# First stage of a fused two-block kernel: norm factor applied to the products, the key/value latent first, and small products between the convolution's tiles

## The edit

The split of the input no longer waits for the norm: `hn.hi` and `hn.lo` are made of input times gain as the input arrives, and the norm factor (`mix.rs`, one number for each token) is multiplied into each result by VectorE as it is read out of PSUM. The order of the tiles is new, the two small norms get buffers of their own, the key and value products stand between the tiles (`beside`) in banks 6 and 7, the gains and the first weight tile are loaded earlier, and the taps inside `front` go by a table. Their sum is 44, so 80 are left to `mla` and its `per_step` becomes 4.

```diff
+def front_order():
+    order = [("ckv", 0), ("cq", 0), ("cq", 1), ("b", 0), ("a", 0), ("krope", 0), ("b", 1), ("a", 1), ("q", 4), ("q", 5),
+             ("b", 2), ("q", 6), ("q", 7), ("a", 2), ("q", 0), ("q", 1), ("b", 3), ("q", 2), ("q", 3), ("a", 3)]
+    beside = {("b", 2): [("kv", 0)], ("q", 7): [("kv", 1)], ("a", 2): [("kv", 2)], ("q", 1): [("kv", 3)],
+              ("b", 3): [("val", 0), ("val", 1)], ("q", 2): [("val", 2)], ("q", 3): [("val", 3), ("val", 4)]}
+    return order, beside
+
+TAPS = {("a", 0): 4, ("krope", 0): 6, ("b", 1): 6, ("a", 1): 4, ("q", 5): 4, ("b", 2): 3, ("q", 7): 3, ("a", 2): 4,
+        ("q", 1): 3, ("b", 3): 3, ("q", 3): 4}
...
+        beside_mix = (mix.bufs[0], st.sb("next_rs", [P, T1]), rows[:, 0:3, :])
         qn = Norm(st, "qn", ...
-                  bufs=mix.bufs, split=(cqn, lambda j: (slice(None), j)))
+                  bufs=beside_mix, split=(cqn, lambda j: (slice(None), j)))
...
             def _(sp):
+                sp.dma_start(kit.gains[:, :], t["gains"]).then_inc(gains_in, 16)
                 for i in range(DT // 2):
                     sp.dma_start(kit.hT[...]...).then_inc(kit.loaded[i], 16)
-                sp.dma_start(kit.gains[:, :], t["gains"]).then_inc(side, 16)
+                    if i == 1:
+                        lin.ring.load_to(sp, 1)
...
             def _(pe):
                 mix.on_pe(pe)
+                for i, key in enumerate(order):
+                    lin.run(pe, lambda n: n == i)
+                    if key == ("cq", 0):
+                        pe.wait_ge(mix.var, 1)
+                        kn.on_pe(pe)
+                    elif key == ("b", 0):
+                        pe.wait_ge(kn.var, 1)
+                        qn.on_pe(pe)
+                    for kind, c in beside.get(key, ()):
+                        if kind == "kv":
+                            keys(c)
+                        else:
+                            vals(c)
...
             def _(act):
+                mix.squares(act)
+                lin.ring.round_to(act, 2)
+                mix.take_root(act)
+                for key in order:
+                    slot, free = rounding(lin, act, key)
...
+                    elif kind == "b":
+                        act.wait_ge(gate_scaled, c + 1)
+                        act.activation(sig[:, c % 2, :], gates[c], ACT.Sigmoid).then_inc(sig_done, 1)
...
             def _(dve):
+                for j in range(DT + 1):
+                    if j < DT:
+                        dve.wait_ge(kit.loaded[j // 2], 16)
+                        own.step(dve.tensor_scalar(hn.hi[:, j, :], kit.hT[:, j, :], kit.gain("g_mix_norm", j), None, ALU.mult))
+                    if j:
+                        dve.scalar_tensor_tensor(out=hn.lo[:, j - 1, :], in0=kit.hT[:, j - 1, :], ...,
+                                                 op0=ALU.mult, op1=ALU.subtract).then_inc(mix.out, 1)
                 mix.variance(dve)
-                mix.finish(dve, own)
+                dve.reciprocal(mix.rs, mix.rs).then_inc(rs_made, 1)
+                for key in order:
+                    if kind == "ckv":
+                        dve.tensor_tensor(two(ckv[:, :]), slot[:, :, 0:HT], two(mix.rs), ALU.mult).then_inc(ckv_copied, 1)
...
+                    elif kind == "a":
+                        dve.tensor_tensor(two(conv_in[:, c, CK - 1:]), slot[:, :, 0:HT], two(mix.rs), ALU.mult)
+                        dve.tensor_tensor(conv_in[:, c, CK - 1:], conv_in[:, c, CK - 1:], sig[:, c % 2, :], ALU.mult)
...
+                    if key in TAPS:
+                        conv.run(dve, own, TAPS[key], there)
```

More of the change, by code:

```diff
@@ L172, in down @@
         return [w[:, a * P:b * P] for w in rows for a, b in DOWN]
+    front_tiles = {("ckv", 0): t["w_ckv"][:, :], ("krope", 0): t["w_krope"][:, :]}
+    for name, where, n, cols in (("cq", "w_cq", 2, D), ("q", "w_uq", 8, 2 * P)):
+        for c, w in enumerate(pieces(t[where], n, cols)):
+            front_tiles[(name, c)] = w
+    for c, w in enumerate(pieces(t["w_ab"], 2 * CT, D)):
+        front_tiles[("ba"[c % 2], c // 2)] = w
     return [
-        ("front", pieces(t["w_ab"], 2 * CT, D) + pieces(t["w_ckv"], 1, D) + [t["w_krope"][:, :]]
-         + pieces(t["w_cq"], 2, D) + pieces(t["w_uq"], 8, 2 * P)),
+        ("front", [front_tiles[key] for key in front_order()[0]]),
         ("peer", pieces(t["w_out"], DT, D) + pieces(t["peer_wq"], DT, D)
@@ L626, in front @@
         conv_in, conv = out["conv_in"], out["conv"]
+        rows = st.sb("rows", [P, 4, T1])
+        rot, kr = rows[:, 0:2, :], rows[0:ROPE, 3, :]
+        gates = [rows[:, 3 - c % 2, :] for c in range(CT)]
         sig = st.sb("sig", [P, 2, T1])
@@ L633, in front, with two @@
         wkv = st.sb("wkv", [P, HEADS * (NOPE + VH)])
-        rot = st.sb("rot", [P, 2, T1])
-        kr = sig[0:ROPE, 0, :]
-        side = st.sem("side_loaded")
+        gains_in, side = st.sem("gains_loaded"), st.sem("side_loaded")
         def halves(k):
             return [hn.pair(slice(None), k, slice(0, HT)), hn.pair(slice(None), k, slice(HT, T1))]
+        def two(x):
+            return x.rearrange("p (a b) -> p a b", a=2)
         mix = Norm(st, "mix", lambda j: kit.hT[:, j, :], None, DT, T1, EPS1,
-                   lambda j: kit.gain("g_mix_norm", j), ps[:, 6:8, :], 2, need=([kit.loaded[j // 2] for j in range(DT)], lambda j: 16),
-                   split=(hn, lambda j: (slice(None), j)))
+                   lambda j: kit.gain("g_mix_norm", j), ps[:, 6:8, :], 2,
+                   need=([kit.loaded[j // 2] for j in range(DT)], lambda j: 16))
@@ L648, in front @@
                   lambda j: kit.gain("g_kv", 0), ps[:, 6:8, :], 2, need=(st.sem("ckv_copied"), lambda j: 1),
-                  bufs=mix.bufs)
+                  bufs=beside_mix)
         cq_copied, ckv_copied = qn.need[0], kn.need[0]
+        order, beside = front_order()
+        rhs = {"q": lambda k: [cqn.pair(slice(None), k)], "cq": lambda k: [hn.pair(slice(None), k, slice(NMETA, T1))]}
         tiles = []
-        for c in range(CT):
-            tiles.append(tile(("b", c), halves, need=(mix.out, lambda k: k + 1)))
-            tiles.append(tile(("a", c), halves))
@@ L656, in front @@
[L656 to L661, removed]
+        for key in order:
+            if key[0] == "q":
+                tiles.append(tile(key, rhs["q"], ks=2, need=(qn.out, lambda k: k + 1)))
+            else:
+                tiles.append(tile(key, rhs.get(key[0], halves), need=(mix.out, lambda k: k + 1)))
@@ L662, in front @@
         lin = SplitLinear(st, two_bank_slots(ps, 0, 3), tiles, kit.part("front"))
-        n_before_q = lin.index[("q", 0)]
+        rs_made, gate_scaled, unmasked = st.sem("rs_made"), st.sem("gate_scaled"), st.sem("conv_scaled")
         gated = st.sem("gated")
@@ L680, in _ @@
                                  .rearrange("p (j n) -> p j n", j=2)).then_inc(kit.loaded[i], 16)
-                sp.dma_start(kit.gains[:, :], t["gains"]).then_inc(side, 16)
+                    if i == 1:
+                        lin.ring.load_to(sp, 1)
                 lin.ring.load_to(sp, 3)
-                sp.dma_start(kit.ident[:, :], t["c_ident"]).then_inc(side, 16)
-                sp.dma_start(kit.tri[:, :], t["c_tri"]).then_inc(side, 16)
                 sp.dma_start(cos[:, :], t["c_cos"]).then_inc(side, 16)
@@ L687, in _ @@
                 sp.dma_start(wkv[:, :], t["w_ukv"]).then_inc(side, 16)
+                sp.dma_start(kit.ident[:, :], t["c_ident"]).then_inc(side, 16)
+                sp.dma_start(kit.tri[:, :], t["c_tri"]).then_inc(side, 16)
                 lin.ring.load_to(sp, len(tiles) + 3)
@@ L691, in _, with keys @@
             def _(pe):
+                def keys(c):
+                    if c == 0:
+                        pe.wait_ge(kn.out, 1)
+                        pe.wait_ge(qn.var, 1)
+                        pe.wait_ge(side, 80)
+                    else:
+                        pe.wait_ge(kv_free, c)
+                    for half in range(2):
+                        mm = pe.matmul(ps[:, 6 + half, 0:HT], wkv[:, c * P:(c + 1) * P],
+                                       ckv[:, half * HT:(half + 1) * HT], start=True, stop=True)
+                    mm.then_inc(kv_done, 1)
@@ L692, in _, with vals @@
+                def vals(j):
+                    pe.wait_ge(kv_free, HEADS // 2 if j < 2 else HEADS // 2 + j - 1)
+                    lo, m = (NMETA + j * P, P) if j < ST else (0, NMETA)
+                    pe.matmul(ps[0:m, 6 + j % 2, 0:CC], ckv[:, lo:lo + m], wkv[:, HEADS * NOPE:],
+                              start=True, stop=True).then_inc(kv_done, 1)
                 pe.wait_ge(kit.made, 1)
                 mix.on_pe(pe)
-                lin.run(pe, lambda n: n < n_before_q)
-                pe.wait_ge(mix.var, 1)
@@ new lines, in _ @@
+                mix.take_root(act)
+                n_steps = 0
+                for key in order:
+                    kind, c = key
```

(146 more changed lines are left out.)

## The computation

```python
hn = rmsnorm(h, g_mix_norm[l])                 # h: 528 tokens (16 meta + 512) x 1024
z = hn @ w_in[l]                               # a | b | c_q | c_kv | k_rope
# conv_group: a, b are z's first 512 and next 512 columns
h = a * sigmoid(b)
h = causal depthwise conv(h, 31 taps) + conv_b; h = silu(layernorm(h))
# mla_group
q = rmsnorm(c_q, g_q) @ w_uq                   # 8 heads x (64 + 32 rope)
kv = rmsnorm(c_kv, g_kv) @ w_ukv               # 8 heads x (64 key + 64 value)
k_r = rope(k_rope_in)                          # 32 rows, shared by the heads
o = causal attention(q, k, v)

def rmsnorm(x, g):
    return x * rsqrt(mean(x * x) + eps) * g
```

## Baseline

| what | value |
|---|---|
| time, median of 3 (lowest to highest) | 3206.59 us (3206.57 to 3220.64) |
| the profiled execution's own time, and its span | 3196.9 us, 3195.1 us |
| TensorE (PE) busy, whole span | 3023.8 us (95%) |
| VectorE (DVE) busy, whole span | 1826.7 us (57%) |
| ScalarE (ACT) busy, whole span | 987.3 us (31%) |
| GpSimd (POOL) busy, whole span | 830.9 us (26%) |
| mean granted TensorE clock | 0.952 |

### Its profile

The page is one execution under the profiler, slowest core; times in us unless marked ns, Lnnn a source line. Parts: engine busy times, 40 slices in busy tenths (PEclk is TensorE's granted clock), DMA queues, the critical chain, the costliest instruction groups (busy, mean ns, idle before and its releaser), DMA issues. The chain is left out here.

```text
span 3195.1 us, 39315 instructions
## 1 busy us (share of the span) xinstructions
PE 3023.8 (95%) x15120; PEld 2595.6 (81%) x15120; DVE 1826.7 (57%) x3185; ACT 987.3 (31%) x1560; POOL 830.9 (26%) x560
## 2 busy tenths in 40 slices
PE   7688999999999999999999999999988899899998
PEld 7454788989899999999999787888767898778886
DVE  6764479999987377778786663321041255332311
ACT  2334223434343322222222423222221366332221
POOL 3100400000000131111110644444421254444442
PEclk9867999999999999999999999999988698999999
DMA  3100335656566798988995222323231000222332
GB/s 125 32 1 1 102 113 172 209 168 203 175 197 188 255 326 312 314 285 312 309 312 182 92 93 79 102 96 99 88 109 58 9 1 1 68 84 93 100 98 74
DMA packets 192798, 450.10 MB, mean 141 GB/s; under 512 B 15924, under 2 KB 107956, under 8 KB 192356
## 3 DMA queue, kind: packets, MB, share of 16 engines
q1 hardware_dynamic: 174036, 378.37, 36.8%
q0 software_dynamic: 18432, 67.12, 6.0%
q10 hardware_dynamic: 144, 2.10, 0.2%
HBM read 386.11 MB, written 60.82 MB: 140 GB/s over the span
## 5 line engine op out<-in xcount | busy, mean ns | idle before, releaser
L257 ACT ACTIVATE w_hi<-w 128x1024 fp32r<-128x1024 f32 (+2 forms) x489 | 507.2, 1039 | 1328.2 <-PE peer_psum L304 486.8
L267 POOL TENSOR_TENSOR w_lo<-w,w_hi 128x1024 fp32r<-128x1024 f32 (+3 forms) x233 | 543.9, 2347 | 931.5 <-ACT w_hi L257 931.4
L267 DVE TENSOR_TENSOR w_lo<-w,w_hi 128x1024 fp32r<-128x1024 f32 x256 | 313.2, 1224 | 221.9 <-ACT w_hi L257 218.4
L302 PE MATMUL peer_psum<-xn_hi,w_hi 128*128 128x448 f32 x1024 | 381.2, 372 | 1.4 <-DVE w_lo L267 1.4
L302 PE MATMUL peer_psum<-peer_w_hi,w_hi 128*128 128x448 f32 x1024 | 374.8, 366 | 0.7 <-ACT peer_act_out L1435 0.7
L303 PE MATMUL peer_psum<-xn_lo,w_hi 128*128 128x448 f32 x1024 | 375.2, 366 | 0.0
L304 PE MATMUL peer_psum<-xn_hi,w_lo 128*128 128x448 f32 x1024 | 375.0, 366 | 0.0
L304 PE MATMUL peer_psum<-peer_w_hi,w_lo 128*128 128x448 f32 x1024 | 374.0, 365 | 0.0
L303 PE MATMUL peer_psum<-peer_w_lo,w_hi 128*128 128x448 f32 x1024 | 374.0, 365 | 0.0
L1290 POOL DMA_INDIRECT peer_gathered<-in_peer_u,peer_chosen_here x64 | 72.4, 1131 | 877.1 <-DMA peer_gate<-peer_gates_out 625.6
L302 PE MATMUL ffn_psum<-ffn_hn_hi,w_hi 128*128 128x512 f32 x704 | 275.8, 392 | 10.5 <-DVE ffn_hn_lo L563 6.6
(11 more groups left out here) (400 smaller groups left out, 5698.4 us busy)
## 6 DMA issues: line engine op xcount, KB each, us to landing
w<-in_peer_uT SPq DMA_DIRECT2D x128, 512.0 KB, 4.1
w<-in_peer_v SPq DMA_DIRECT2D x128, 512.0 KB, 5.4
w<-in_f_w_gu SPq DMA_DIRECT2D x88, 512.0 KB, 3.7
peer_act<-peer_act_out SPq DMA_DIRECT2D x128, 224.0 KB, 4.3
peer_gate<-peer_gates_out SPq DMA_DIRECT2D x14, 2048.0 KB, 10.1
peer_gates<-peer_gate SPq DMA_DIRECT2D x32, 896.0 KB, 5.6
peer_act_in<-peer_act SPq DMA_DIRECT2D x128, 224.0 KB, 4.0
w<-in_f_w_down SPq DMA_DIRECT2D x32, 512.0 KB, 3.5
```

What stands on the lines that cost most here:

```text
L257: act.activation(self.hi[:, x, 0:c], self.buf[:, x, 0:c], ACT.Copy).then_inc(self.rounded, 1)
L267: eng.tensor_tensor(self.lo[:, x, 0:c], self.buf[:, x, 0:c], self.hi[:, x, 0:c].bitcast(F32), ALU.subtract).then_inc(self.split, 1)
L302: pe.matmul(out, w[0], x[0], start=start, stop=False)
```

## Forecast, written ahead of the run

No engine was taken as always busy; chains with TensorE waiting bound the first 168 us. About 43 us gained there less 18 us given back in the attention, about 25 us net, gave 3181 us, range 3163 to 3197.

## Timing with the edit

New time over old: 0.9962, so close to no change.

The changed kernel took 3196.62 us (median; 3187.43 to 3204.06), the kernel before, in runs beside it, 3209.03 us (3192.86 to 3220.64). The ratio is 0.9962 with a 95% interval of 0.995 to 0.9975: 12.4 us faster by the medians, 8 to 16 us by the interval. About half of the forecast 25 us came.

The account below looks back on a forecast made before the run.

Parts of the forecast that it names:

- The holes of the old order: First stage: TensorE's waits of 10.1 us for the split input, 9.4 and 8.0 around small norms, 14.1 at the end, filled.
- the key and value products' waits: First stage: most of TensorE's waits at the key and value products are hidden, saving 5 us.
- 43 us in the first stage: First stage: all gains together, so that the attention starts near 125 us in place of 168.
- it fits into 125 us, though with little room: VectorE in the first stage: busy 116.2 us, loses about 27 us of taps, gains about 8 us of scaling.
- the first tile's earlier start: Start of the first stage: TensorE starts its tiles about 8 us earlier.
- its own pace: First tile: TensorE runs it at its own pace and not at that of the split, about 5 us.
- the norms: First stage: TensorE loses the holes around the two small norms, about 19 us.
- the tail: End of the first stage: shorter, since the copies are done earlier, about 6 us.
- 18 us given back: Attention steps: four taps each, not two, lengthen them by 18 us, between at least 11 and at most 27.
- The way to the other side: VectorE bounds the first stage, only 25 us gained there, attention pays 27 us; kernel about 3209 us; 0.03 for slower.

## Afterwards

### Why the prediction was right in its direction and twice too large

The kernel became 12.4 us faster (ratio 0.9962, interval 0.995 to 0.9975), where 25 us were forecast. **The main cause of the measured outcome:** the first stage became 28.0 us shorter, since TensorE no longer waits for the first norm and around the two small norms; and the attention behind it became 13.2 us longer, since it took over 40 of the convolution's taps. The traces show 14.7 us net up to the attention's end.

- **The holes of the old order, right but for one term.** It was forecast that the waits ahead of the first tile, around the small norms and at the stage's end would be filled. The first tile started at 17.9 us and not at 24.6, the waits of 9.4 and 8.0 us around the norms are gone, and the wait at the stage's end fell from 14.1 to 9.4 us. With the split put back behind the norm and all else as changed, the attention started 8.9 us later: so much is the early split's. The other 19.1 us come with the new order, the taps moved out, and some 4 us with a split of two VectorE instructions a block in place of three, which no run takes apart further. The term that missed is the key and value products' waits, forecast to save 5 us: their 4.2 us went, but a new wait of 3.7 us for ScalarE's copy of such a product came.
- **43 us in the first stage, wrong: it was 28.0.** The step that failed is "it fits into 125 us, though with little room". It counted VectorE's busy time over the whole stage and not where the work stands in its queue. The total did fit: VectorE was busy 89.3 of 140 us, where about 97 were counted. And a high share did no harm by itself: before the change VectorE was busy 57.1 of 65 us between 36 and 101 us, and TensorE 64.5. What is new is that ScalarE now waits for VectorE's scaled results. From 60 to 104 us VectorE was busy 39.8 of 44 us, 24.4 us of it with taps that no engine waited for in this stage, while the rope rows and the scaling of the gates stood behind them in its queue; ScalarE waited 9.9 us for the one and up to 5.0 us for the other, in front of the rounding of the next weights; and TensorE stood idle for 13.5 us in four holes, three for weights and one of 3.7 us for ScalarE's copy of a key product. With 41 of this stage's 44 taps left out the attention started 10.5 us earlier, at 129.5 us, which is most of the missing 15 us. With the same 44 taps placed behind the later tiles TensorE was through 12.4 us earlier, so it was their place that starved TensorE; the attention then started at 134.0 us, since the last taps, under GpSimd's splits, ended the stage at 132.8. The longest hole, 5.0 us ahead of tile q4, had a second cause: two subtractions of VectorE ahead of the rope rows took 3.72 us beside a split of GpSimd. Where rounding one tile further ahead moved that split away, they took 1.53 us and the hole was 2.9 us; with the taps left out it was 2.7.
- **The rest of the missing 15 us.** Of the forecast's terms the first tile's earlier start gave 6.7 us (8 forecast), its own pace 6.2 (5; it took 12.4 us before and 6.1 after), the norms 19.3 (19), the tail 4.7 (6), and the key and value products 0.5 (5): 37.4 us and not 43. The holes for weights, 9.8 us between 66 and 97 us and another of 1.5 us at 111 us, take 11.3 of them, which leaves 26.1; the 1.9 us by which the measured 28.0 is more were not traced. The holes ahead of the three large tiles b2, a2 and b3, 6.3 us, stayed at 6.2 us when the rounding stood one tile further ahead, so the order of the roundings is not shown to be their cause.
- **18 us given back, somewhat too much: it was 13.2.** The mechanism was right. With two taps in a step in place of four the attention took 146.2 us for 158.8, and 145.6 before the change. VectorE was busy 77.5 of 82 us in these steps, so that they are bound by it; the idle time that it had before took in more of the added 27 us than was assumed.
- **The way to the other side** that was named, VectorE as the bound of the first stage with 25 us gained there and 27 us paid in the attention, came near in its first number (28.0) and not in its second (13.2). VectorE was no bound by its amount of work, as the same taps in a later place show, and it was ScalarE that waited for VectorE.
- **The range of 3163 to 3197 us** held the time, 3196.6, at its very edge, and the 0.85 for faster by over 0.5% was too sure: the median came out 0.4% faster.

One rival that looks right in the list of waits was wrong: the single longest wait, 9.9 us of ScalarE for the rope rows, was not worth removing by itself. With these copies moved behind a later tile the hole moved to that tile (5.95 us), and the attention started at 141.4 us.

### What to carry to other kernels

When work is moved into gaps, ask of each engine not only whether its total fits, but what stands behind each added instruction in its queue: filler such as convolution taps belongs behind everything that another engine waits for (here that let TensorE finish the stage 12.4 us earlier, though the attention started only 6.0 us earlier and the whole time didn't show it), and an engine that copies results and also feeds a weight ring passes its waits on to TensorE. Work that is moved to a later stage has a price there, to be read from the idle time of that stage's steps: 27 us of taps cost 13 us in the attention. Where whole runs scatter by more than the effect, marks at the stage's borders tell what the total can't.

### What the runs showed of the hardware

Some of VectorE's instructions were stretched while GpSimd worked. Two subtractions that took 1.52 us with GpSimd idle (kernel before), and 1.53 us where rounding one tile further ahead had moved the split away from them, took 3.72 us in the changed kernel, started 0.14 us behind a split on GpSimd; the timeline of VectorE before, then of VectorE and of GpSimd after:

```profile
123.74 1.52 DVE L388 TENSOR_TENSOR front_cq_lo<-front_mix_tmp,front_cq_hi 128x512 fp32r<-128x512 f32 x2
```

```profile
56.57 3.72 DVE L393 TENSOR_TENSOR front_cq_lo<-front_rows,front_cq_hi 128x512 fp32r<-128x512 f32 x2
```

```profile
56.43 2.48 POOL L272 TENSOR_TENSOR w_lo<-w,w_hi 128x1024 fp32r<-128x1024 f32 x1 [3.15 <-ACT w_hi L262]
```

Likewise, with the taps placed late, three VectorE instructions in a row took 2.56 to 2.71 us each, under three splits on GpSimd that took 7.86 us together, where a tap alone takes about 0.67 us; one splitting instruction let through one VectorE instruction. The third of them, the start of a channel (0.54 us alone), has one tensor input and was stretched alike. The Trainium skill's page "SBUF — State Buffer", section "SBUF: two separate sides", says that VectorE and GpSimd share a pair of ports as an exclusive lock, held for a whole instruction, which VectorE needs among other cases for two inputs in SBUF. These rows agree: the instructions in the row of three lasted about as long as one split each. A reciprocal, with one input, took 3.35 us beside a split of 2.69 us, the same as beside none.

The granted TensorE clock between 60 and 104 us was 0.84 of full speed (between the levels of 2.4 and 1.2 GHz) with 13.5 us of holes, and 1.00 with the taps placed later, where the holes in that window were 7.5 us; the matmuls behind the longest hole were slower too: the first one of tile q4 took 0.80 us behind the hole of 5.03 us, and 0.50 us behind the one of 2.67 us with the taps left out. Not every hole cost that: behind the one of 3.27 us the first 128x264 matmul took 0.36 us and those after it 0.28 us, as in the stretch before 66 us.
